# The delta rule's output norm: sums of squares into columns per head and token half, inverted on 16 columns and transposed back to rows

**Profile.** One profiled execution on the slowest core, in us unless ns is written; L12 is line 12 of the kernel. 1 busy time (PEld: TensorE's weight loads), 2 busy tenths in 40 slices (PEclk: granted clock), 3 DMA queues, 4 the chain that ended last, 5 costly groups with the idle time before them and its releaser, 6 DMA issues.

```text
span 2781.3 us, 37633 instructions
## 1 busy us (share of the span) xinstructions
PE 2538.1 (91%) x15494; PEld 2115.4 (76%) x15494; DVE 1617.4 (58%) x3087; ACT 963.7 (35%) x1549; POOL 844.1 (30%) x695
## 2 busy tenths in 40 slices
PE   7999999999999999999999999998978777777768
PEld 7998998989999999999989998887863232322323
DVE  6557994527566558975345563345256656666562
ACT  5444643514344445553324421632012111221111
POOL 1016770001000017740010000000056666666664
PEclk9999999999999999999999999999989787878878
DMA  6566872034555555751035544441489999999996
GB/s 216 187 177 122 193 172 91 1 125 149 186 167 167 187 148 155 179 152 61 16 124 187 191 142 147 137 136 61 140 307 380 368 371 361 368 383 369 368 385 241
DMA packets 324731, 557.34 MB, mean 200 GB/s; under 512 B 16200, under 2 KB 245586, under 8 KB 324562
## 3 DMA queue, kind: packets, MB, share of 16 engines
q1 hardware_dynamic: 250834, 286.48, 34.8%
q0 software_dynamic: 73728, 268.47, 25.2%
HBM read 553.85 MB, written 1.05 MB: 200 GB/s over the span
## 4 chain that ended last, share of the span: by engine, by line
PE 81%; DVE 8%; issue 7%; ACT 2%; POOL 1%; DMA 0%; another core or an unknown queue 0%; DVEq 0%; POOLq 0%
PE bank L2465 17%; PE bank L339 14%; PE bank L409 9%; PE bank L408 9%; PE bank L410 8%; PE banks_to L409 3%; PE banks_to L408 3%; PE banks_to L410 3%; DVE banks_to L992 3%; PE banks_to L1185 2%; PE banks_to L339 2%; DVE gdn_conv L1077 2%; PE bank L1185 2%; PE bank L684 1%; PE banks_to L1954 1%
## 5 line engine op out<-in xcount | busy, mean ns | idle before, releaser
L408 PE MATMUL bank<-operand_hi,weights_high 128*128 128x256 f32 x2432 | 689.3, 283 | 6.3 <-DVE operand_lo L784 4.8
L409 PE MATMUL bank<-operand_lo,weights_high 128*128 128x256 f32 x2432 | 685.7, 282 | 0.0
L410 PE MATMUL bank<-operand_hi,weights_low 128*128 128x256 f32 x2432 | 679.0, 279 | 0.0
L408 PEld LDWEIGHTS bank<-operand_hi,weights_high 128*128 128x128 f32 x2432 | 458.0, 188 | 10.2 <-issue 4.6
L410 PEld LDWEIGHTS bank<-operand_hi,weights_low 128*128 128x128 f32 x2432 | 463.4, 191 | 0.0
L409 PEld LDWEIGHTS bank<-operand_lo,weights_high 128*128 128x128 f32 x2432 | 458.6, 189 | 0.2
L386 POOL TENSOR_TENSOR weights_low<-weights,weights_high 128x1024 fp32r<-128x1024 f32 x128 | 308.5, 2447 | 445.2 <-ACT weights_high L349 445.2
L349 ACT CAST weights_high<-weights 128x1024 fp32r<-128x1024 f32 x392 | 386.0, 1043 | 74.7 <-DMA weights<-in_ffn_w_in 74.7
L400 DVE TENSOR_TENSOR weights_low<-weights,weights_high 128x1024 fp32r<-128x1024 f32 x264 | 314.1, 1243 | 91.0 <-ACT weights_high L349 90.9
L2465 PE MATMUL bank<-proj,residual 128*128 128x512 f32 x484 | 250.1, 660 | 76.7 <-issue 76.7
L2465 PE MATMUL bank<-weights,residual 128*128 128x512 f32 x480 | 239.9, 644 | 66.0 <-issue 64.8
(11 more groups left out here) (436 smaller groups left out, 3861.8 us busy)
## 6 DMA issues: line engine op xcount, KB each, us to landing
weights<-in_ffn_w_in SPq DMA_DIRECT2D x88, 1024.0 KB, 5.1
weights<-in_mix_w_in SPq DMA_DIRECT2D x64, 1024.0 KB, 11.5
weights<-in_ffn_w_out SPq DMA_DIRECT2D x44, 1024.0 KB, 4.9
weights<-in_w_in SPq DMA_DIRECT2D x24, 1024.0 KB, 5.5
weights<-in_cnv_w_o SPq DMA_DIRECT2D x8, 1024.0 KB, 6.3
weights<-in_gdn_w_o SPq DMA_DIRECT2D x8, 1024.0 KB, 5.0
weights<-in_mix_w_out SPq DMA_DIRECT2D x8, 1024.0 KB, 5.0
weights<-in_peer_w_q SPq DMA_DIRECT2D x8, 1024.0 KB, 5.2
```

Source lines behind the costliest of these rows:

```text
L408: t.matmul(out, w_hi, x_hi, start=start, stop=False, skip_group_check=skip)
L409: t.matmul(out, w_hi, x_lo, start=False, stop=False, skip_group_check=skip)
L410: return t.matmul(out, w_lo, x_hi, start=False, stop=stop, skip_group_check=skip)
```

**Old kernel.**

| what | us |
| --- | --- |
| time, median of 3 runs | 2788.47 |
| the profiled execution's own time | 2782.93 |
| its span | 2781.3 |
| TensorE matmul busy | 2538.1 (91%) |
| VectorE busy | 1617.4 (58%) |
| ScalarE busy | 963.7 (35%) |
| granted TensorE clock, mean over the span | 0.944 of full |

**Reference program.**

```python
def rmsnorm(x, w):
    xf = x.astype(jnp.float32)
    y = xf * lax.rsqrt(jnp.mean(xf * xf, axis=-1, keepdims=True) + RMS_EPS)
    return (y * w.astype(jnp.float32)).astype(x.dtype)

def l2norm(x):
    return x * lax.rsqrt(jnp.sum(x * x, axis=-1, keepdims=True) + 1e-6)

# in gated_deltanet
    q = l2norm(q.reshape(b, l, GDN_HEADS, GDN_DK)) * (GDN_DK ** -0.5)
...
    o = chunk_gated_delta_rule(q, k, v, g, beta)
    zf = z.astype(jnp.float32).reshape(b, l, GDN_HEADS, GDN_DV)
    o = rmsnorm(o, norm_w) * jax.nn.silu(zf)
    return o.reshape(b, l, GDN_HEADS * GDN_DV).astype(qkv.dtype) @ w_o
```

**Change tried.** The eight accumulating one-hot matmuls become sixteen matmuls with one moving column: the squares of one head and token half (128 x 128) are the weights, a column of ones moves, and the sum comes out as a column of 128 tokens. This is done for the query norms and for the output norm. Mean, reciprocal and root then act on 128 x 16 instead of 8 x 256. Two transposes bring the result back to 8 rows of 256, ScalarE copies these from PSUM, and the rows are spread as before. For the output norm the sums of heads 0 to 3 are issued ahead of the wait for the squares of heads 4 to 7. The keep-going matmuls are 3 behind the sums and 3 behind the transposes, where there were 6 ahead of the sums and 12 behind them.

```diff
+def tensor_head_columns(X, m, bank, squares, heads):
+
+    for h in heads:
+        for c in range(2):
+            ins = X.tensor.matmul(m.bank[bank][:, 8 * c + h:8 * c + h + 1], squares(h)[:, c * P:(c + 1) * P], m.ones[:, 0:1],
+                                  start=True, stop=True)
+    return ins
+
+
+def head_columns(m, bank):
+    return m.bank[bank][:, 0:16].rearrange("p (c h) -> p c h", c=2)
...
     w.wait_ge(*E.at(l, "q_sums"))
-    V.by(v.tensor_scalar(m.hrow[:, 5, :], m.bank[3][0:8, 0:NT], RMS_EPS * P, RMS_EPS * P * 1e-6, ALU.mult, ALU.add), l, "q_sums")
+    V.by(v.tensor_scalar(m.q_eps[:, :, :], head_columns(m, 3), RMS_EPS * P, RMS_EPS * P * 1e-6, ALU.mult, ALU.add), l, "q_sums")
...
-    tensor_keep_going(X, m, 6)
+    X.bank_free(6)
+    w.wait_ge(*A.at(l, "o_squared", 0, 1))
+    tensor_head_columns(X, m, 6, lambda h: conv[:, 8 + h, :], range(4))
     w.wait_ge(*A.at(l, "o_squared", 1, 1))
-    X.bank_free(6)
-    tensor_head_sums(X, m, E, (l, "o_norms"), lambda i: conv[:, 8 + i, :], 8, 6)
-    X.free[6] = [V.at(l, "o_norms", "mean")]
-    tensor_keep_going(X, m, 12)
+    E.by(tensor_head_columns(X, m, 6, lambda h: conv[:, 8 + h, :], range(4, 8)), l, "o_norms")
+    tensor_keep_going(X, m, 3)
     w.wait_ge(*A.at(l, "o_root"))
+    for c in range(2):
+        ins = t.transpose(m.bank[6][0:8, NT + c * P:NT + (c + 1) * P], m.o_inverse[:, c, :], m.ident[:, :])
+    E.by(ins, l, "o_turned")
+    X.free[6] = [A.at(l, "o_rows")]
+    tensor_keep_going(X, m, 3)
+    w.wait_ge(*A.at(l, "o_rows"))
...
-    V.by(v.scalar_tensor_tensor(out=m.norm16[0:8, :], in0=m.bank[6][0:8, 0:NT], scalar=1.0 / P, in1=m.hrow[:, 5, :], op0=ALU.mult,
+    V.by(v.scalar_tensor_tensor(out=m.o_inverse[:, :, :], in0=head_columns(m, 6), scalar=1.0 / P, in1=m.q_eps[:, :, :], op0=ALU.mult,
                                 op1=ALU.add), l, "o_norms", "mean")
     w.wait_ge(*V.at(l, "o_norms", "mean"))
-    V.by(v.reciprocal(m.norm16[0:8, :], m.norm16[0:8, :]), l, "o_norms", "inverse")
+    V.by(v.reciprocal(m.o_inverse[:, :, :], m.o_inverse[:, :, :]), l, "o_norms", "inverse")
...
-    A.by(a.activation(m.norm16[0:8, :], m.norm16[0:8, :], ACT.Sqrt), l, "o_root")
+    A.by(a.activation(m.o_inverse[:, :, :], m.o_inverse[:, :, :], ACT.Sqrt), l, "o_root")
+    w.wait_ge(*E.at(l, "o_turned"))
+    A.by(a.copy(m.norm16[0:8, :], m.bank[6][0:8, NT:2 * NT]), l, "o_rows")
...
-    tensor_head_sums(X, m, S.delta_pe, (l, "q_sums"), lambda i: m.spare[:, i, :], 8, 3)
+    S.delta_pe.by(tensor_head_columns(X, m, 3, lambda h: m.spare[:, h, :], range(8)), l, "q_sums")
```

More of the change, by code:

```diff
@@ L224, in __init__ @@
         self.eps = sb("rms_eps", [P, 16])
+        self.q_eps, self.o_inverse = sb("query_eps_columns", [P, 2, 8]), sb("out_inverse_columns", [P, 2, 8])
         self.stat = self.stat_[:, :]
```

**Forecast.** The output norm's serial path, sums through mean, reciprocal and root to the spread, was taken to bound each layer: 2.2 us gained in all, about 1 us lost to the clock, some 1.2 us left; 2787.2 us, range 2783.5 to 2791.5.

**Outcome.** Run time stayed within half a per cent, up by 0.35%.

| | us | runs |
| --- | --- | --- |
| before, median | 2789.24 (2787.34 to 2792.85) | 7 |
| after, median | 2799.81 (2797.16 to 2801.13) | 7 |
| ratio after to before | 1.0035, 95% interval 1.0025 to 1.0045 | |
| profiled execution before, its span | 2782.93, 2781.3 | 1 |
| profiled execution after, its span | 2797.16, 2795.7 | 1 |

The change made the kernel slower by 0.35%, about 10 us. The profiled execution before was faster than every other run of that kernel, so the two spans, 14.4 us apart, overstate the difference.

A forecast was written before the change was run, and what follows sets the result against it.

The forecast's parts named there:

- The sums themselves hardly get shorter: Output norm's sums on TensorE: sixteen one-hot records take about 3.6 us, and 32 weight loads need about 3.6 us too.
- The mean can start only about 0.25 us earlier: Output norm: sums start some 1.3 us earlier, but VectorE gates until 557.56 us, so the mean gains only about 0.25 us.
- The spread starts about 1.1 us earlier per layer: Output norm's spread of rows, after savings and added transposes, copy and hand-overs: 1.1 us earlier per layer, 2.2 in all.
- about 2.1 us saved: Output norm: reciprocal and root fall from 1.74 and 0.41 to 0.2 us each, and the mean saves 0.2 us.
- the transposes, the copy and the hand-overs, put at 1.2 us: Output norm: two transposes, the copy to rows and two more hand-overs add about 1.2 us by estimate.
- The query sums stay as long: nothing gained: Query norm stage: sums keep their length and the layer norm's chain beside them sets the end, so no gain.
- A longer low stretch may cost about 1 us in all: TensorE clock after the spread, already 0.50 in both layers: one-column matmuls and idle waits lengthen it, costing about 1 us.
- The rival named in one sentence: Clock halves earlier and longer, in both layers and after query sums: 3 us more per layer, about 2793; slower outcome 0.09.

**Why the prediction was wrong.**

The prediction was 2787.2 us, 2783.5 to 2791.5, most likely within 0.2%. The kernel took 2799.81 us, 0.35% (0.25 to 0.45) slower, an outcome that the prediction had given a chance of 0.09.

The main cause is the granted clock. The new sums load 128 columns of weights for each single column that they stream, and in the changed kernel the clock fell to 0.50 during such a run of loads or right behind it. In the output norm (at about 556 us in the first layer) about 17 us in each layer ran at half speed, where there were about 3 and 7 before; the query sums lost clock too. The stages of the two sums lost 9.5 us in all. With nothing altered but the moving operand, 128 columns of ones instead of one, and the order of the result columns, the same number of matmuls and loads took 2790.16 us, a ratio of 0.9996 (0.9987 to 1.0006) to the kernel before: the whole loss was gone.

Point by point:

- "The sums themselves hardly get shorter": right at full clock. 32 loads took 3.65 us when the clock held, forecast 3.6 us. In the changed kernel they took 4.18 us, as the last of them ran at half speed. (The row that the prediction points at for its 3.6 us of row sums has 3.12 us of loads; the matmuls themselves took 3.62 us.) The Trainium skill, "TensorE: Matmul & The Clock Gate", section on LDWEIGHTS, says that a load takes time by its columns, P / 1.2 ns, an estimate of 107 ns for 128; the trace agrees nearly where the clock was full, with 114 ns from load to load (3.65 us / 32).
- "The mean can start only about 0.25 us earlier", as VectorE is still gating: right, 0.36 us against the stage's start. Reciprocal and root took 0.25 and 0.22 us, where 0.2 us each were estimated, and the mean 0.17 instead of 0.41 us, where a saving of 0.2 us was.
- "The spread starts about 1.1 us earlier per layer": right as a mechanism, and seen where the clock held. With 128-column sums the spread started 1.4 us earlier against the stage's start. The prediction's "about 2.1 us saved" on mean, reciprocal and root is 1.95 us by its own figures, and 1.93 us were measured; the transposes, the copy and the hand-overs, put at 1.2 us, cost 0.9 us (from the end of the root to the spread 1.03 us, where it was 0.13). In the changed kernel the spread started only 0.6 us earlier (560.39 against 560.60, with a stage that began 0.36 us later), since the transposes and the six keep-going records ahead of it ran at half speed.
- "The query sums stay as long: nothing gained": the step missed that they could lose. In the first layer they took 5.53 us instead of 3.61 us, and `cnv_o` behind them began at half speed; in the second they took 3.70 us at full clock, and `cnv_o` took 8.80 us instead of 7.44. The two stages lost 1.94 and 1.36 us.
- "A longer low stretch may cost about 1 us in all": this is the step that failed. The stages lost 9.5 us net; with the 2.8 us added that the shorter chain gained where the clock held (1.4 us a layer), the clock cost about 12 us by estimate. The rival named in one sentence, the clock halving earlier and for longer in both places, is what happened; it was priced at 2793 us and was worth 2799.8 us. Its price let the spread and the start of the projection run slow. The half-speed stretch began earlier, at the end of the sums, and lasted about 17 us in each layer.

The trace of the kernel before had held the warning. Its key sums already had the one-column form, and the prediction read from them the length of the loads and nothing else. The windows around them, in the kernel before:

```profile
359.80:363.20 3.40, 3.40 (x33) 3.40 (x32) 3.40 (x10) 2.48 (x3) 3.22 (x2) 1.00 0.52 176
363.40:366.60 3.20, 3.20 (x16) 3.20 (x17) 3.20 (x10) 0.00 (x0) 2.95 (x2) 0.50 0.96 280
...
1172.00:1175.60 3.60, 3.60 (x33) 3.60 (x34) 3.60 (x11) 2.27 (x3) 3.41 (x2) 1.00 0.34 103
1175.80:1179.00 3.20, 3.20 (x17) 3.20 (x16) 3.20 (x10) 0.00 (x0) 2.30 (x1) 0.50 0.91 293
```

In both layers the clock stood at 1.00 during the key sums and at 0.50 right behind them, amid projections that keep PE full. The row sums of the queries in the same kernel had 1.00 in the stretch behind them. The pattern holds over the six kernels profiled. One-column sums (32 records each) ran 22 times: 12 times for the keys, 6 for the queries, 4 for the output. In 21 of these the clock fell to 0.50 during the sums or within 2 us behind them. The query and output sums as rows, or with 128 columns, ran 14 times, and the clock fell neither during them nor in the 2 us behind them.

The fewer keep-going matmuls are a lesser cause, sized only roughly. Put into the kernel before, with its row sums, they gave a ratio of 1.0010 (0.9999 to 1.0022), a spread of about 6.0 us instead of 3.7 and 4.5, and in the one trace 3.8 us lost in the output norm's stages. With the one-column sums kept and the keep-going matmuls put back, the ratio was 1.0020 (1.0011 to 1.0030), still slower than before. The fewer keep-going matmuls may also be why the 128-column sums came out level and not faster: in that execution too the clock fell within the spread (0.65), which gave back what the shorter chain had gained. That explanation is not shown: no kernel with 128-column sums and all the keep-going matmuls was run.

About 1 us of the 10.6 us between the medians is not placed: the 9.5 us are from one execution of each kernel, and the medians from 7.

**What to carry to other kernels.**

When a matmul is turned round so that its result comes out as a column, its cost is not only its length: look at the granted clock right behind such matmuls where the kernel already has some, and price the stages that follow at half speed. If the weight load sets the pace anyway, streaming as many columns as the load has costs next to nothing: 32 records of the query sums took 3.81 us with 128 columns, and 3.70 us with one, both at full clock. And matmuls put in to hold the clock stand in the engine's order: behind a fall they run at half speed themselves, and hold back the work behind them.

**What the runs showed of the hardware.**

- The clock fell while TensorE showed no idle time: with PE and PEld both 1.00 of the window from 554.50 to 556.00 us, the next microsecond had 0.51. The Trainium skill, "TensorE: Matmul & The Clock Gate", Part 1, says that the chip sets the clock by how busy TensorE has been recently. The busy share of the profile did not tell the two cases apart here: with the same loads and 128 columns per load, the window of the sums and the one behind it had 1.00, though TensorE was idle for about 1.1 of 2.9 us in the latter.
- Weight loads slow down with the granted clock too: six keep-going loads took 1.40 us at 0.50 in the changed kernel (about 233 ns each), and 0.75 us at 1.00 with the 128-column sums (125 ns each).
- Of the same output norm code, two executions had the fall at different points: in the spread with 4.89 us of loads, and behind it with 3.31 us. One trace alone does not tell what such a stage costs.
